# 24 index-score products moved from one block into the k steps of six projection units

**Profiler page.** How to read it: one execution, slowest core, us unless ns; L and a number is a source line. 1 busy time by engine, 2 the same in 40 slices (tenths; PEclk the granted TensorE clock), 3 DMA queues, 4 the chain that set the end, 5 groups by cost and what they waited for, 6 DMA issues and landing times.

```text
span 2749.9 us, 30541 instructions
## 1 busy us (share of the span) xinstructions
PE 2607.3 (95%) x11840; PEld 2038.2 (74%) x11840; DVE 1222.0 (44%) x1702; ACT 586.6 (21%) x688; POOL 701.7 (26%) x615
## 2 busy tenths in 40 slices
PE   6999999979989899999999999999999998899995
PEld 4668878868878677787888888888888876555583
DVE  2799999374454333345641231321334004233344
ACT  3310241133332344312110000000011022333303
POOL 2123333312221400133433333333333323200020
PEclk9989999989999799999999999999999999999998
DMA  3022222732222400243111111111111110100011
GB/s 132 30 69 92 92 89 95 268 126 91 87 91 89 145 1 1 70 152 138 46 48 51 46 47 52 46 46 53 46 46 58 46 35 31 42 1 1 1 31 61
DMA packets 53306, 185.11 MB, mean 67 GB/s; under 512 B 6048, under 2 KB 9120, under 8 KB 52576
## 3 DMA queue, kind: packets, MB, share of 16 engines
q1 hardware_dynamic: 35328, 117.52, 13.2%
q10 hardware_dynamic: 17888, 66.33, 6.4%
HBM read 141.37 MB, written 42.21 MB: 67 GB/s over the span
## 4 chain that ended last, share of the span: by engine, by line
PE 82%; issue 9%; DVE 3%; DMA 2%; ACT 2%; POOL 1%; ACTq 0%; SPq 0%; DVEq 0%; POOLq 0%
PE pair L549 63%; PE pair L566 4%; PE pair L827 2%; PE pair L581 2%; PE pair L655 2%; PE pair L826 2%; PE pair L708 2%; PE pair L696 1%; DMA pen_dram<-pen 1%; PE pair L612 1%; POOL ysp L527 1%; PE pair L588 0%; DVE actA L1200 0%; DMA ydram<-cy 0%; PE pair L676 0%
## 5 line engine op out<-in xcount | busy, mean ns | idle before, releaser
L549 PE MATMUL pair<-actA,w_hi 128*128 128x512 f32 x3040 | 940.9, 391 | 0.0
L549 PEld LDWEIGHTS pair<-actA,w_hi 128*128 128x128 f32 x3040 | 569.9, 188 | 121.3 <-issue 4.2
L549 PE MATMUL pair<-actA,w_lo 128*128 128x512 f32 x1520 | 592.0, 389 | 0.0
L549 PE MATMUL pair<-actB,w_hi 128*128 128x512 f32 x1792 | 552.9, 390 | 0.0
L510 POOL TENSOR_TENSOR pad<-pad 128x1 f32<-128x1 f32 x198 | 42.8, 216 | 1926.0 <-PE pair L549 1347.6
L514 POOL TENSOR_TENSOR w_lo<-raw,w_hi 128x1024 fp32r<-128x1024 f32 (+2 forms) x198 | 450.2, 2274 | 15.9
L549 PEld LDWEIGHTS pair<-actB,w_hi 128*128 128x128 f32 x1792 | 336.3, 188 | 71.0 <-issue 1.4
L549 PE MATMUL pair<-actB,w_lo 128*128 128x512 f32 x896 | 348.6, 389 | 0.0
L549 PEld LDWEIGHTS pair<-actA,w_lo 128*128 128x128 f32 x1520 | 285.6, 188 | 59.8
L512 POOL CAST w_hi<-raw 128x1024 fp32r<-128x1024 f32 (+2 forms) x198 | 194.4, 982 | 0.0
L549 PEld LDWEIGHTS pair<-actB,w_lo 128*128 128x128 f32 x896 | 168.2, 188 | 35.1
(11 more groups left out here) (243 smaller groups left out, 2900.3 us busy)
## 6 DMA issues: line engine op xcount, KB each, us to landing
raw<-w_in SPq DMA_DIRECT2D x80, 512.0 KB, 3.5
raw<-w_mlp SPq DMA_DIRECT2D x64, 512.0 KB, 3.5
proj<-stage ACTq DMA_DIRECT2D x52, 512.0 KB, 2.6
gates<-proj ACTq DMA_DIRECT2D x24, 512.0 KB, 5.4
raw<-w_out SPq DMA_DIRECT2D x16, 512.0 KB, 3.5
cin<-proj ACTq DMA_DIRECT2D x4, 1536.0 KB, 9.9
raw<-w_up SPq DMA_DIRECT2D x24, 256.0 KB, 2.8
X<-xT SPq DMA_DIRECT2D x8, 512.0 KB, 8.5
```

The source lines that it names most:

```text
L549: last = nc.tensor.matmul(pair[par][:, cols], w[:, par, wk], x[:, cols], start=(k == 0 and i == 0), stop=(k == kt - 1 and i == 2))
```

**Timings so far.**

- median of 3 runs: 2753.71 us
- the profiled execution, its time: 2751.68 us
- its span: 2749.9 us
- its mean granted TensorE clock: 0.971 of full speed
- TensorE matmuls busy: 2607.3 us, 95%
- VectorE busy: 1222.0 us, 44%
- ScalarE busy: 586.6 us, 21%
- TensorE's share of the chain that ended last: 82%
- a 512 KB store `proj<-stage`, from issue to landing: 2.6 us
- idle time of TensorE before score matmuls, ended by ScalarE's relu: 12.2 us

**Task.**

```
h = rmsnorm(x); proj = h @ w_in           # q, k, v, index q/k/w, recurrence, convolution, gates
sc = relu(einsum('bqhd,bsd->bqhs', qi_b, ki))     # 4 index heads of width 64
sc = einsum('bqhs,bqh->bqs', sc, wi_b)
sc = where(key_pos <= t, sc, -inf)
_, idx = top_k(sc, 256)                            # then attention over the keys idx
```

**Modification.** The scores are made in the order of query blocks 7 down to 2. Each of units 3 to 8 carries the four scores of one block: three of them behind its k steps 3, 7 and 11 (of 16, counted over both halves), the fourth behind its last matmul. ScalarE's relus stand behind its reading of the unit before, and VectorE adds the blocks up in the same turned order. The order of the top-k, blocks 2 to 7, stays.

```diff
 def misc_plan():
     uses = [("stat", "x"), "iwT"]
-    uses += [("idx", b, h) for b in range(2, NB) for h in range(IDX_HEADS)]
+    uses += [("idx", b, h) for b in range(NB - 1, 1, -1) for h in range(IDX_HEADS)]
...
-            def product(n, par, hn, kt, hi, lo):
+            def product(n, par, hn, kt, hi, lo, between=None):
...
                             last = nc.tensor.matmul(pair[par][:, cols], w[:, par, wk], x[:, cols],
                                                     start=(k == 0 and i == 0), stop=(k == kt - 1 and i == 2))
+                        if between and (half, k) != (1, kt - 1):
+                            between(half * kt + k)
                 last.then_inc(unit_mm, 1)
...
             pe.wait_ge(ik_copied, 16)
-            for b in range(2, NB):
-                for h in range(IDX_HEADS):
-                    key = ("idx", b, h)
-                    wait_room(pe, key)
-                    lo_p = (h % 2) * 64
-                    ks = att[0:64, 0, :] if h % 2 == 0 else ik_up[64:128, :]
-                    for c0 in range(0, P * (b + 1), HALF):
-                        c1 = min(c0 + HALF, P * (b + 1))
-                        mm = nc.tensor.matmul(mpair(key)[:, c0:c1],
-                                              att[lo_p:lo_p + 64, 1 + h // 2, b * P:(b + 1) * P],
-                                              ks[:, c0:c1], start=True, stop=True)
-                    mm.then_inc(R(key), 1)
+
+            def score(b, h):
+                key = ("idx", b, h)
+                wait_room(pe, key)
+                lo_p = (h % 2) * 64
+                ks = att[0:64, 0, :] if h % 2 == 0 else ik_up[64:128, :]
+                for c0 in range(0, P * (b + 1), HALF):
+                    c1 = min(c0 + HALF, P * (b + 1))
+                    mm = nc.tensor.matmul(mpair(key)[:, c0:c1],
+                                          att[lo_p:lo_p + 64, 1 + h // 2, b * P:(b + 1) * P],
+                                          ks[:, c0:c1], start=True, stop=True)
+                mm.then_inc(R(key), 1)
+
             for n in range(3, N_QK):
-                product(n, n % 2, n // 2, 8, hA, lA)
+                b = NB + 2 - n
+
+                def scores(i):
+                    if n == 3 and i == 3:
+                        pe.wait_ge(ik_copied, 16)
+                    if i % 4 == 3:
+                        score(b, i // 4)
+                product(n, n % 2, n // 2, 8, hA, lA, scores)
+                score(b, 3)
...
-                if n == 2:
-                    c = 0
-                    for b in range(2, NB):
-                        for h in range(IDX_HEADS):
-                            wait_ready(act, ("idx", b, h))
-                            if c >= 2:
-                                act.wait_ge(idx_used, c - 1)
-                            w = P * (b + 1)
-                            nc.scalar.activation(sq[:, c % 2, 0:w], mpair(("idx", b, h))[:, 0:w], ACT.Relu) \
-                              .then_inc(F(("idx", b, h)), 1)
-                            c += 1
+                if n >= 2 and n + 1 < N_QK:
+                    b, c = NB + 1 - n, (n - 2) * IDX_HEADS
+                    for h in range(IDX_HEADS):
+                        wait_ready(act, ("idx", b, h))
+                        if c >= 2:
+                            act.wait_ge(idx_used, c - 1)
+                        w = P * (b + 1)
+                        nc.scalar.activation(sq[:, c % 2, 0:w], mpair(("idx", b, h))[:, 0:w], ACT.Relu) \
+                          .then_inc(F(("idx", b, h)), 1)
+                        c += 1
...
-            for b in range(2, NB):
+            for b in range(NB - 1, 1, -1):
                 w = P * (b + 1)
                 sc = pen[:, off(b):off(b) + w]
```

**After the run.** Change in run time: +1.1%.

| | before | after |
|---|---|---|
| median of 15 runs | 2753.06 us | 2789.28 us |
| ratio of the times, 95% interval | | 1.0107 [1.0081, 1.0133], some 29 us |
| profiled execution, time / span | 2751.68 / 2749.9 us | 2789.79 / 2788.0 us |
| mean granted TensorE clock | 0.971 | 0.966 |
| TensorE / VectorE on the chain that ended last | 82% / 3% | 70% / 17% |

The median of after also holds runs in which the chip gave a lower clock; the ratio leaves them out. The change makes the kernel about 1.1% slower.

The account below looks back on a forecast made before the run. The prediction took TensorE to bound the kernel, with 82% of the span on its chain. It added 24 to 26 us, mainly from the late top-k, to 2753.7 for about 2778 us, range 2764 to 2791.

Parts of the forecast that it names:

- the waits taken from TensorE: In the score block, 76.23 to 103.48 us, TensorE sat idle 12.2 us for ScalarE's relu; the change can remove these waits.
- the lost overlap of two heads in the array: In the score block two heads on different row halves overlap; spread among projection matmuls, each score runs alone.
- the order behind the top-k: Gate phase: after 554.3, 0.5, parking 10, 0.4, store 10.4, convolution and decays 30.3; first level product at 606, 26 us later.
- the parking transfer: Gate phase, penalties to DRAM: 20.4 us behind three loads before the change, estimated at 10 us without them.
- some lateness is hidden: The top-k ended at 487.4 us, 30 us before anybody asked for it; ScalarE parks the penalties at 517.98 us.
- the price of a score among the projection matmuls: Units 3 to 8: 28.4 us for 16,896 score columns, weight loads perhaps 1 to 2 more; unit 8 ends about 2 later.
- the 554.3 of the sum: VectorE's top-k, starting near 174 us after the last score near 171, was to end near 554 instead of 487.4.
- the shift reaches the end: Behind the first level product TensorE has almost no slack, so the end moves too, by 24 to 26 us.

**Why the prediction was right, and which term was off.**

**The main cause is shown: the last index score comes so late that VectorE's top-k, which starts behind it, ends after the point where the gate phase needs its penalties.** The top-k's end moved from 487.4 to 564.6 us, and the first level product of the recurrence from 579.5 to 612.1. In the old kernel with nothing changed but a wait that let VectorE start the top-k at 185 us, the first level product stood at 613.4 us and the time grew by a ratio of 1.0135 [1.0081, 1.0189]; the change's is 1.0107 [1.0081, 1.0133], and the fastest runs of the two took 2780.99 and 2780.34 us. With the scores spread as in the change, but 7 of the 32 rounds of the top-k left out so that it ended at 482 us, the first level product went back to 590.0 us and the ratio to 1.0051 [1.0029, 1.0073]. The 10.5 us that remain there are TensorE's own price for the scattered scores. In the changed kernel they do not come on top of the wait for the top-k, but they let the top-k start that much later.

**Right: that the waits taken from TensorE would buy nothing.** The forecast set the 12.2 us of waits for ScalarE against the lost overlap of two heads in the array. After the change no score matmul waits for ScalarE, yet the score block and units 3 to 8 together went from 92.8 us (76.2 to 169.0) to 103.7 (to 179.8).

**Right: the order behind the top-k.** The forecast was: ScalarE stops at the first gate unit, where it asks for the penalties that the top-k makes, TensorE runs dry, then come the parking transfer (the penalties to DRAM), the first convolution store and 30.3 us to the first level product. Measured: ScalarE waits 38.9 us, TensorE 19.5 us, parking 6.9 us (10 estimated, from no row of its own), store 9.5 us (10.4), and 30.5 us from its landing at 581.6 to 612.1. The parking became three times faster than its 20.4 us of before, when it was issued 1.8 us behind the first of three loads. In the changed kernel those loads were issued 38 us ahead of it.

**Right: some lateness is hidden.** With the top-k of the old kernel held back by 40.5 us instead of 77, so that it ended 37.0 us late, the time stayed: 1.002 [0.999, 1.0051]. The forecast hid the 30 us until ScalarE asks and counted on a parking of 10 us; the parking of 6.9 us hides some more.

**Off: the price of a score among the projection matmuls.** The forecast took it from a float32 statistic over 128 rows that cost 1.72 us between two units, 28.4 us for all columns and 1 to 2 us more, so that unit 8 ended 2 us later; with its last score it ended 10.8 us later. Units 3 to 8 and the scores take 103.7 us where six units alone took 65.5: 38.2 us for 24 scores, not 30. A 1,024-column score and its twelve matmuls take 4.85 us; with the same scores over all 128 rows they take 4.49. The difference, 0.36 us, times 24 is 8.6 us, and in that run the top-k started 9.1 us and the first level product stood 7.7 us earlier. There units and scores took 94.7 us, 2 us more than before the change, as forecast. So the missing term is the change between products over 64 rows and over 128, where the weight load no longer hides behind the matmul before: over 64 rows a score's first load began with the score itself (78.83 us), over 128 rows while the matmul before was still running (78.36 us, the score at 78.58). The Trainium skill says in "TensorEngine Tiling (Array Packing)", Key Properties, that changing the tiling mode, and not just the tile, drains TensorE. The trace agrees: the way in and out together cost 0.36 us. The first level product, forecast at 606, stood at 612.1: the top-k ended 10.3 us later than the 554.3 of the sum, and the faster parking and store gave 4 back.

**Right but rough: that the shift reaches the end.** The 32.6 us at the first level product were 30.9 at the first attention; spans differ by 38.1 us because in the profiled run of the change the second attention took 8.1 us longer, at half clock. Seven of the 15 timed runs took 2780 to 2783 us, 27 to 30 us more than the median before. That such stretches came and went between runs of one kernel is an inference from times some 10 us apart, since each kernel has one trace. In the run with scores over all 128 rows one hid the gain: it took 2788.94 us, with 15 us more in the first attention. That the forecast of 2778 us came within 5 us of 2753 times 1.0107 is in part luck: 10.3 us too little for the top-k's end met 4 too much for parking and store, and of the 6 us that were left some 2 were lost again on the way to the first attention.

**Not settled:** why the clock came back about 34 us after the first logits in one kernel and about 65 us in another, with the same work. No run here separates that. Nor was the order of the top-k tried. The scores are made for block 7 first, while the top-k begins with block 2, whose scores come last. Block 7's sum was ready at 98.6 us, and VectorE, which adds up all blocks before its first maximum, was busy for 27 of the 103 us from 76.2 to 179.6 us:

```profile
98.30 0.29 DVE L1251 TENSOR_TENSOR pen<-pen,cst 128x128 f32<-128x128 f32 x1
```

Whether a top-k that follows the order of the scores would win back the lateness is not shown.

**What to carry to other kernels.**

Before moving small work off a full engine, find who waits for its last piece, and subtract the slack: here an end 37 us late was free, and one 77 us late cost about 30. Filling gaps on the busy engine by spreading work out delays the end of that work even if it costs the engine nothing; whether its consumer could take the pieces as they come is worth a look, though no run here did. And price an interleaved matmul by one of its own shape, with its change of rows on either side.

**What the runs showed of the hardware.**

Between split matmuls over 128 rows a float32 matmul over 64 rows cost 0.36 us more than the same columns over 128 rows; in the old block the heads on the two halves of the rows ran at once, and a pair of 1,024-column scores took 3.09 us with its waits (97.49 to 100.58 us), less than twice the 1.72 us of one such product over 128 rows. The parking transfer of 128 x 4,608 float32 values (2.36 MB) took 6.9 us with no load ahead of it, 16.5 us when issued 5.9 us behind the first of three loads of 1.5 MB, and 20.4 us when issued 1.8 us behind it. After a wait the granted clock stayed at half through about 30 us more of the same attention in some runs than in others, which went with 15 us more (236.2 against 221.7): more than the 8 us that one of the tested edits gained at the first level product. Such stretches must be located in the trace before two times are compared.
